# A tenth buffer for expert weights, and another order of flag read, last scatter and output store, in a top-4-of-32 expert layer

**Trace summary.** One profiled execution on the slowest core, in us unless ns is written; L12 is line 12 of the kernel. 1 busy time (PEld: TensorE's weight loads), 2 busy tenths in 40 slices (PEclk: granted clock), 3 DMA queues, 4 the chain that ended last, 5 costly groups with the idle time before them and its releaser, 6 DMA issues.

```text
span 1434.3 us, 20313 instructions
## 1 busy us (share of the span) xinstructions
PE 1306.6 (91%) x8265; PEld 716.6 (50%) x8265; DVE 498.3 (35%) x905; ACT 291.7 (20%) x603; POOL 69.6 (5%) x114
## 2 busy tenths in 40 slices
PE   6998998989899899999999989888998989888996
PEld 6857887877798543433433333333333333333332
DVE  5575454555753332412412232123221231213212
ACT  5534335433431111101100100011000100011000
POOL 0011123212000000000000000000000000000000
PEclk9999999999999999999999999999999999999998
DMA  9323333313267979999999999999999999999994
GB/s 289 118 100 108 119 125 112 119 60 118 60 234 250 394 282 429 428 427 428 429 427 429 429 427 430 428 429 429 427 430 427 429 430 427 430 428 427 430 427 194
DMA packets 69780, 464.73 MB, mean 324 GB/s; under 512 B 6206, under 2 KB 26392, under 8 KB 45016
## 3 DMA queue, kind: packets, MB, share of 16 engines
q1 hardware_dynamic: 69348, 461.71, 78.9%
q10 hardware_dynamic: 372, 2.18, 0.4%
HBM read 462.83 MB, written 1.05 MB: 323 GB/s over the span
## 4 chain that ended last, share of the span: by engine, by line
PE 58%; DMA 28%; DVE 9%; issue 1%; ACT 1%; POOL 1%; SPq 0%; DVEq 0%; POOLq 0%; ACTq 0%
DMA ring<-in_exp_w 27%; PE bank L897 18%; PE bank L920 10%; PE bank L580 4%; PE bank L768 3%; PE bank L480 3%; PE bank L481 3%; PE bank L482 3%; PE bank L495 2%; PE bank L496 2%; PE bank L497 2%; PE bank L778 2%; DVE EA L1385 2%; PE bank L866 2%; DVE x L1360 1%
## 5 line engine op out<-in xcount | busy, mean ns | idle before, releaser
L897 PE MATMUL bank<-ring,merged 128*64 128x512 f32 x1536 | 343.1, 594 | 32.9 <-DMA ring<-in_exp_w 32.9
L1360 DVE TENSOR_TENSOR x<-x,bank 128x512 f32<-128x512 f32 x132 | 84.4, 681 | 673.0 <-PE bank L866 673.0
L897 PEld LDWEIGHTS bank<-ring,merged 128*64 128x64 f32 x1536 | 110.6, 137 | 258.8 <-issue 220.7
L920 PE MATMUL bank<-ring,EA 128*64 128x512 f32 x768 | 171.5, 595 | 23.6 <-DVE EA L1399 23.6
L1448 ACT ACTIVATE A<-bank 128x512 f32<-128x512 f32 x90 | 52.4, 598 | 470.5 <-PE bank L897 448.2
L968 DVE TENSOR_TENSOR w_lo<-ring,w_hi 128x1024 fp32r<-128x1024 f32 x78 | 97.1, 1253 | 93.7 <-ACT w_hi L1448 93.7
L920 PEld LDWEIGHTS bank<-ring,EA 128*64 128x64 f32 x768 | 53.0, 137 | 139.4 <-issue 96.0
L1448 ACT ACTIVATE w_hi<-ring 128x1024 fp32r<-128x1024 f32 x78 | 82.0, 1061 | 109.5 <-PE bank L497 68.5
L480 PE MATMUL bank<-h_hi,w_hi 128*128 128x256 f32 x304 | 91.0, 299 | 1.1 <-DVE h_lo L1038 1.1
L481 PE MATMUL bank<-h_lo,w_hi 128*128 128x256 f32 x304 | 86.7, 285 | 0.0
L482 PE MATMUL bank<-h_hi,w_lo 128*128 128x256 f32 x304 | 86.6, 285 | 0.0
(11 more groups left out here) (261 smaller groups left out, 1378.5 us busy)
## 6 DMA issues: line engine op xcount, KB each, us to landing
ring<-in_exp_w SPq DMA_DIRECT2D x144, 2048.0 KB, 31.9
A<-in_exp_w SPq DMA_DIRECT2D x24, 2048.0 KB, 32.2
PY<-in_exp_w SPq DMA_DIRECT2D x23, 2048.0 KB, 30.8
ring<-in_w_in SPq DMA_DIRECT2D x39, 1024.0 KB, 5.3
ring<-in_w_branch SPq DMA_DIRECT2D x6, 1024.0 KB, 5.9
ring<-in_w_mem_kv SPq DMA_DIRECT2D x4, 1024.0 KB, 5.2
EA<-in_exp_w ACTq DMA_DIRECT2D x1, 2048.0 KB, 8.0
A<-in_w_out SPq DMA_DIRECT2D x1, 2048.0 KB, 8.1
```

The source lines that it names most:

```text
L897: ins = mm(bank[hs, :], xgT[:, j // 2, kc, j % 2 * CAP:(j % 2 + 1) * CAP], w[:, row * 2 * D + c * W:row * 2 * D + (c + 1) * W], start=(kc ...
L920: ins = mm(YB[hs, :], actT[:, (2 * c + s) * CAP:(2 * c + s + 1) * CAP], w[:, c * D + half * W:c * D + (half + 1) * W], start=(s + c == 0), ...
L1360: tt(x[:, t, s], x[:, t, s], (C0, C1)[half][:, :], ALU.add).then_inc(S("c_added"), 1)
```

**Timings so far.**

- time, median of 3 runs: 1434.51 us (1433.12 to 1436.62)
- the profiled execution's own time: 1436.31 us
- its span in the trace: 1434.3 us
- TensorE matmul busy: 1306.6 us (91%)
- VectorE busy: 498.3 us (35%)
- ScalarE busy: 291.7 us (20%)
- HBM read, whole span: 462.83 MB
- DMA share and rate, 600 to 1400 us: 1.01, 428 to 429 GB/s
- DMA share in the chain that ended last: 28%

**Task.**

```python
x = x + merged @ w_out                      # x: (256 tokens, 1024)
h = rms_norm(x, norm_ffn)
logits = h @ router_w + router_b            # 32 experts
top_val, top_idx = lax.top_k(logits, 4)
gate = softmax(top_val)
# for each expert e, on the tokens that chose it:
u   = h[tok] @ w1[e] + b1[e]               # w1: 32 x 1024 x 2048, float32
glu = minimum(u[:, :1024], 7); lin = clip(u[:, 1024:], -7, 7)
act = glu * sigmoid(1.702 * glu) * (lin + 1)
y   = (act @ w2[e] + b2[e]) * gate          # w2: 32 x 1024 x 1024, float32
out = x + segment_sum(y, tok)
```

**Patch.** The early place for weights gets a second piece (`AHEAD = 2`), in `EA[:, 0:4]`; what lived there (biases, router weights, ranks, gates, one-hot matrices) moves into tiles that are free by then (`ajunk`, `PY`, `rotb`, `const`, `gains`). The load of ring slot 7 (`PY`) then waits until the bias kept there has been transposed. The overflow flag is read between the first four experts and the loop over the rest. The last scatter is taken out of the rounds and done once behind them, into four banks, with four adds; the output is stored in four quarters, each when its add is done.

```diff
--- before.py
+++ after.py
@@ -151,7 +151,7 @@
 QUADS = E // GROUP
 HALVES = E + 2
 PAIRS_E = E // 2 + 1
-AHEAD = 1
+AHEAD = 2
 RUN1 = 2
 RUN2 = 4
 
@@ -317,7 +317,7 @@
 
 
         slots = [ring[:, s, :] for s in range(PIECES)] + [A1[:, 2:6, :].rearrange("p a b -> p (a b)"), PY[:, :]]
-        ahead = [EA[:, 4:8, :].rearrange("p a b -> p (a b)")]
+        ahead = [EA[:, 4:8, :].rearrange("p a b -> p (a b)"), EA[:, 0:4, :].rearrange("p a b -> p (a b)")]
 
         def piece_slot(j, s):
 
@@ -352,7 +352,8 @@
 
         family = {"mT": "hT", "nT": "hT", "kt": "vt", "bt": "vt", "lak": "lab", "lrb": "lab", "lrk": "lab", "lw": "lora",
                   "la": "lora", "lg": "lora", "ck": "qk", "cq": "qk", "aq": "qk", "ak": "qk", "av": "cv", "ckT": "qkT",
-                  "cqT": "qkT", "aqT": "qkT", "akT": "qkT", "bn": "gn", "gm": "gn", "gv": "gn"}
+                  "cqT": "qkT", "aqT": "qkT", "akT": "qkT", "bn": "gn", "gm": "gn", "gv": "gn",
+                  "iX": "iXT", "sY": "sR"}
         ledger, by_kind, in_bank = {}, {}, []
 
         def Filled(kind):
@@ -393,20 +394,17 @@
                 eng.wait_ge(S(name), value)
 
 
-        b1T, b1raw = EA[:, 1, 0:W], EA[:, 1, W:2 * W]
-        rw = EA[:, 2, 0:KC * E].rearrange("p (k e) -> p k e", e=E)
-        rank = EA[:, 2, 256:256 + 2 * (E + 2)].rearrange("p (t e) -> p t e", t=NT)
-        gate = EA[:, 2, 384:384 + 2 * (E + 2)].rearrange("p (t e) -> p t e", t=NT)
-        rbias = EA[:, 2, 512:512 + E]
-        lgt = EA[:, 2, 576:576 + 2 * E].rearrange("p (t e) -> p t e", t=NT)
-        sel = EA[:, 2, 640:640 + 2 * E].rearrange("p (t e) -> p t e", t=NT)
-        eqs = EA[:, 2, 704:704 + 2 * E].rearrange("p (t e) -> p t e", t=NT)
-        cnt = EA[:, 2, 768:768 + 2 * E].rearrange("p (t e) -> p t e", t=NT)
-        tie = EA[:, 2, 832:832 + 2 * E].rearrange("p (t e) -> p t e", t=NT)
-        zer = EA[:, 2, 896:896 + E]
-        G = EA[:, 3, 0:4 * CAP].rearrange("p (t c) -> p t c", t=NT)
-        Gw = EA[:, 0, 0:4 * CAP].rearrange("p (t c) -> p t c", t=NT)
-        GTw = EA[:, 3, 256:512]
+        b1T, b1raw = ajunk[:, :], PY[:, 0:W]
+        rw = rotb[:, :, :, :].rearrange("p a h k -> p (a h k)").rearrange("p (k e) -> p k e", e=E)
+        ranks_ = const[:, 1536:1536 + 2 * (E + 2)]
+        rank = ranks_.rearrange("p (t e) -> p t e", t=NT)
+        gate = const[:, 1664:1664 + 2 * (E + 2)].rearrange("p (t e) -> p t e", t=NT)
+        choice = gains[:, :, :].rearrange("p a b -> p (a b)")
+        rbias, zer = choice[:, 0:E], choice[:, 384:384 + E]
+        lgt, sel, eqs, cnt, tie = (choice[:, 64 * i:64 * i + 2 * E].rearrange("p (t e) -> p t e", t=NT) for i in range(1, 6))
+        Gw = const[:, 768:1024].rearrange("p (t c) -> p t c", t=NT)
+        G = const[:, 1024:1280].rearrange("p (t c) -> p t c", t=NT)
+        GTw = const[:, 1280:1536]
         xgT = merged[:, :, :].rearrange("p (b k) (e c) -> p b k (e c)", b=2, c=2 * CAP).rearrange("p b k (e c) -> p b (k e) c", c=2 * CAP)
         glu, sig = EA[:, 4, 0:W], EA[:, 4, W:2 * W]
         lin, actT = EA[:, 5, 0:W], EA[:, 5, W:2 * W]
@@ -875,8 +873,7 @@
 
             def expert(r, g, j):
 
-                k = r * E + GROUP * g + j
-                n = r * (E + 1) + GROUP * g + j
+                k = n = r * E + GROUP * g + j
                 gq = r * QUADS + g
 
                 reached(pe, "act_ready", k)
@@ -930,18 +927,23 @@
                     gather(r, 0, half - 2)
                 for j in range(GROUP):
                     expert(r, 0, j)
+                more = None
+                if isinstance(r, int):
+                    pe.wait_ge(S("flag_ready"), 1)
+                    more = pe.value_load(flagi[0:1, 0:1], min_val=0, max_val=1)
                 with pe.Fori(1, QUADS) as g:
                     for j in range(GROUP):
                         expert(r, g, j)
-                scatter(r * (E + 1) + E, 0)
-                scatter(r * (E + 1) + E, 1)
-
-            serve(0)
-            pe.wait_ge(S("flag_ready"), 1)
-            more = pe.value_load(flagi[0:1, 0:1], min_val=0, max_val=1)
+                return more
+
+            more = serve(0)
             with pe.If(more > 0):
                 with pe.Fori(1, T // CAP) as r:
                     serve(r)
+            pe.wait_ge(S("y_last"), 1)
+            for i, bank in enumerate((U0, U1, TU, GB)):
+                t, s = i // 2, (LO, HI)[i % 2]
+                mm(bank[:, :], GTw[s, t * P:(t + 1) * P], ysb[s, :], start=True, stop=True).then_inc(S("c_last"), 1)
 
 
         @block.vector
@@ -1341,7 +1343,7 @@
                     link(v.reciprocal(flag[:, t:t + 1], flag[:, t:t + 1]))
                     link(ts(gate[:, t, 0:E], gate[:, t, 0:E], flag[:, t:t + 1], None, ALU.mult))
                     v.tensor_copy(Gw[:, t, :].rearrange("p (h c) -> p h c", h=2)[:, :, 0:E], rep(gate[:, t, 0:E], 2)).then_inc(S("gate_ready"), 1)
-                v.tensor_reduce(flag[:, 3:4], EA[:, 2, 256:256 + 2 * (E + 2)], AX, ALU.max).then_inc(S("rmax_ready"), 1)
+                v.tensor_reduce(flag[:, 3:4], ranks_, AX, ALU.max).then_inc(S("rmax_ready"), 1)
                 dve.wait_ge(S("allmax_ready"), 1)
                 link(ts(flag[:, 1:2], flag[:, 0:1], float(CAP) - 0.5, None, ALU.is_gt))
                 v.tensor_copy(flagi[:, :], flag[:, 1:2]).then_inc(S("flag_ready"), 1)
@@ -1361,8 +1363,7 @@
 
             def expert(r, g, j):
                 e, gq = GROUP * g + j, r * QUADS + g
-                k = r * E + e
-                n = r * (E + 1) + e
+                k = n = r * E + e
 
                 def own(ins, i):
 
@@ -1404,12 +1405,10 @@
                 if not isinstance(r, int):
 
                     dve.wait_ge(S("Gw_ready"), r * E)
-                    ts(EA[:, 2, 256:256 + 2 * (E + 2)], EA[:, 2, 256:256 + 2 * (E + 2)], -float(CAP), None,
+                    ts(ranks_, ranks_, -float(CAP), None,
                        ALU.add).then_inc(S("rank_shifted"), 1)
                     dve.wait_ge(S("rank_shifted"), r)
 
-                    v.memset(ysb, 0.0).then_inc(S("y_evac"), 1)
-                    v.memset(GTw, 0.0).then_inc(S("gt_evac"), 1)
                     dve.wait_ge(S("xg_filled"), r * HALVES)
                     one_hot(0)
                 else:
@@ -1422,19 +1421,25 @@
                     dve.wait_ge(S("gate_turned"), 1)
                 for j in range(GROUP):
                     expert(r, 0, j)
+                more = None
+                if isinstance(r, int):
+                    dve.wait_ge(S("flag_ready"), 1)
+                    more = dve.value_load(flagi[0:1, 0:1], min_val=0, max_val=1)
                 with dve.Fori(1, QUADS) as g:
                     for j in range(GROUP):
                         expert(r, g, j)
-                for t in range(NT):
-                    add_back(r * (E + 1) + E, t)
-
-            serve(0)
-            dve.wait_ge(S("flag_ready"), 1)
-            more = dve.value_load(flagi[0:1, 0:1], min_val=0, max_val=1)
+                return more
+
+            more = serve(0)
             with dve.If(more > 0):
                 with dve.Fori(1, T // CAP) as r:
                     serve(r)
-            v.engine_nop().then_inc(S("all_added"), 1)
+            v.engine_nop().then_inc(S("x_last"), 1)
+            dve.wait_ge(S("x_last"), 1)
+            for i, bank in enumerate((U0, U1, TU, GB)):
+                t, s = i // 2, slice(i % 2 * W, (i % 2 + 1) * W)
+                dve.wait_ge(S("c_last"), i + 1)
+                tt(x[:, t, s], x[:, t, s], bank[:, :], ALU.add).then_inc(S("x_last"), 1)
 
 
         @block.scalar
@@ -1668,7 +1673,7 @@
                 act.wait_ge(S("top_ready"), t + 1)
                 a.activation(eqs[:, t, :], lgt[:, t, :], ACT.Exp, bias=small[:, t, 7:8]).then_inc(S("lexp_ready"), 1)
 
-            def expert(g, j, n):
+            def expert(g, j):
                 k = GROUP * g + j
                 for i, bank in enumerate((U0, U1)):
 
@@ -1682,7 +1687,7 @@
                 act.wait_ge(S("glu_ready"), k + 1)
                 a.activation(sig, glu, ACT.Sigmoid, scale=ALPHA).then_inc(S("sig_ready"), 1)
                 act.wait_ge(S("gt_filled"), k + 1)
-                act.wait_ge(S("c_filled"), 4 * n + 4)
+                act.wait_ge(S("c_filled"), 4 * k + 4)
                 copy(GTw, GB[:, 0:T]).then_inc(S("gt_evac"), 1)
                 products(act, g, j, 5)
                 copy(ysb, YB[:, :]).then_inc(S("y_evac"), 1)
@@ -1692,17 +1697,21 @@
                     act.wait_ge(S("gate_turned"), 1)
                     copy(GTw, GB[:, 0:T]).then_inc(S("gt_evac"), 1)
                 for j in range(GROUP):
-                    expert(r * QUADS, j, r * (E + 1) + j)
+                    expert(r * QUADS, j)
+                more = None
+                if isinstance(r, int):
+                    act.wait_ge(S("flag_ready"), 1)
+                    more = act.value_load(flagi[0:1, 0:1], min_val=0, max_val=1)
                 with act.Fori(1, QUADS) as g:
```

(23 more changed lines are left out.)

**Predicted.** The weight stream was taken to bound the kernel behind about 530 us. The end would shrink from 12.5 us to 2 + 3.1 + 0.2 + 2.5 = 7.8 us, giving 1429.5 us, range 1426.5 to 1433.0.

**Effect.** The edit hardly moved the run time (-0.43%).

| | before | after |
|---|---|---|
| time, median | 1435.14 us (1433.12 to 1437.22) | 1429.09 us (1428.33 to 1430.73) |
| ratio after / before | | 0.9957, 95% interval 0.9948 to 0.9966 |
| span of the profiled execution | 1434.3 us | 1427.2 us |
| TensorE matmul busy | 1306.6 us | 1302.8 us |
| HBM read | 462.83 MB | 462.83 MB |

The change takes off 6.05 us by the medians.

A forecast was written before the change was run, and what follows sets the result against it.

The forecast's parts named there:

- 12.5 us less 7.8 us: From ScalarE's last copy to the end: 5.7 + 2.7 + 4.1 = 12.5 us before, 7.8 us after, about 4.8 us less.
- The tenth slot is worth nothing: Weight stream of the experts: the extra slot is used once, piece i + 8 still waits for piece i; gain 0 us.
- The second early load finds room: Ahead of the experts: the load is asked for at about 407 us and the queue has room at 415 to 420 us.
- a stall of a weight transfer of the mixers: At 415 to 440 us: w_branch or w_in held up, 9 us, giving 1439 us; slower by over 0.3%: 0.05.
- ScalarE's branch costs 2 us: At the kernel's end: ScalarE's branch now stands before its last signal, charged at 2 us.
- Four matmul pairs and adds in 3.1 us: In the last scatter: four matmul pairs at 0.6 us in a row, adds behind them, 2.4 + 0.7 = 3.1 us.
- The last quarter lands in 2.5 us: At the final store: the last quarter of the output lands in about 2.5 us instead of 4.1.

**Why the prediction was right, and which step was mis-sized.**

The prediction was 1429.5 us, with all of the gain at the end of the kernel; the kernel takes 1429.1 us, 6.05 us less than before where 5.0 were forecast. That the two times lie only 0.4 us apart is in part luck: the kernel before had a median of 1434.51 us when the forecast was made and of 1435.14 us beside the changed one, and two errors in the sum, 1.7 us too much and 0.6 us too little, partly cancel. The sum itself, 12.5 us less 7.8 us, makes 4.7 us and not the 4.8 us written there, and the last 0.2 to 0.3 us to the forecast have no term. The main cause of the measured gain is the new end. From the end of ScalarE's last copy to the end of the span 12.9 us became 6.7 us. The changed kernel with its slot taken back took 1428.5 us, and the kernel before with the slot and the moved tiles alone took 1436.1 us, where the kernel before took 1434.6 us beside them (ratio 1.0009, 0.9997 to 1.0021: no gain, and not clear of noise).

**The tenth slot is worth nothing: right.** It was argued that the extra piece is loaded once, and that piece i + 8 still waits for piece i, so that the request behind the last hole of the queue comes when it came. From the first expert matmul to the last product with w2 it is 909.12 us before and 909.52 us after. With the slot taken back it is 909.43 us. The queue, which had run nearly without a pause from 512 to 528 us, starts about 3 us later and is empty again at 526 to 528 us (share 0.03).

**The second early load finds room: right.** The queue's share at 415 to 420 us went from 0.31 to 0.93, and TensorE stayed busy without a gap from 415 to 440 us. The way in which the change could have been slower, a stall of a weight transfer of the mixers, did not occur.

**ScalarE's branch costs 2 us: wrong.** The changed kernel has ScalarE's branch ahead of its signal for the last scatter, and the prediction charged 2 us for it. That was the mis-sized term: from the end of ScalarE's last copy to TensorE's first matmul of the scatter it is 0.28 us. With its flag read early, ScalarE goes through the branch while its last copy still runs; the small copy that signals TensorE begins 0.02 us behind it. The pieces of the chain of waits of the changed kernel (start us, us, what; ACTq is ScalarE's sequencer):

```profile
1419.88 0.04 ACT const L1453
1419.92 0.03 issue
1419.95 0.04 ACTq L1705
1419.99 0.03 issue
1420.02 0.05 ACTq L1711
1420.07 0.43 issue
1420.50 0.21 ACT negh L1453
1420.71 0.04 issue
```

The lines L1705 (end of the loop) and L1711 (the branch) are that control flow, done at 1420.07 us, and the copy lasts to 1420.48 us. What is left of the 2 us is the signalling copy and the step to TensorE, 0.28 us. With the flag read put back behind the loop, ScalarE waited 0.82 us there. Why a branch cost 1.8 us on VectorE (below) and nothing here stays open; the prediction took the two for alike.

**Four matmul pairs and adds in 3.1 us: too small.** The prediction added four pairs of matmuls at 0.6 us and one add of 0.7 us. It is 3.71 us. The first add begins 1.23 us behind the first matmul (1.16 us in the kernel before), and the four adds then run back to back in 2.48 us: all eight matmul instructions take 1.99 us, so VectorE sets the pace and not TensorE.

**The last quarter lands in 2.5 us: near.** The quarters landed in 2.0 to 2.3 us, median 2.2 us, where the whole output took 4.1 us. With the output stored at once the end was 1.7 us longer, and the kernel took 1430.5 us.

The Trainium skill, in "DMA: Bandwidth & Descriptors", section "Anatomy of one DMA — SWDGE (gpsimd) path", fits a transfer to 2.0 us and its bytes at 436 GB/s, for another queue than this one; that makes an estimate of 2.6 us for a quarter and 4.4 us for the whole. The measured 2.2 and 4.1 us are a little less and agree in their difference.

**Where the 6.2 us of the end come from.** Undone one at a time in the changed kernel, by one trace each: four banks instead of two 2.1 us, quarters instead of one store 1.7 us, the early flag read 0.8 us. The medians show the first two (1430.5 us for each, against 1429.1 us) and not the third (1428.2 us). In the kernel before, the second half of the scatter was slowed by a lower clock too (below), so part of the banks' share is clock. The remaining 1.6 us are what is left, not a measurement of their own. They fit the branch: 1.80 us leave VectorE's end (next), and the way from ScalarE's copy to TensorE's first matmul of the scatter is 0.23 us longer than before. In the kernel before, 2.66 us passed between VectorE's last add and the store; with the flag read early and all else as it was, 1.80 us still passed for the branch and the empty instruction that signals behind it, and the time did not change clearly (ratio 0.9997, 0.9988 to 1.0006). In the changed kernel VectorE has the branch behind it before the last scatter arrives (it idles 7.5 us ahead of its last adds), and the store is issued as soon as the last add ends. So moving the adds behind the branch was worth more than moving the read of the flag.

The Trainium skill, in "Runtime: NRT & Kernel Launch", section "Instruction fetch mechanics", says that a taken branch whose target is outside of the loaded code forces a fetch before the engine goes on. The trace of the kernel before shows 24 KB moved in that gap, which would fit. But the changed kernel also moves 24 KB in the two microseconds around ScalarE's branch, and nothing waits there; that a fetch makes the 1.8 us is argued, not shown.

**The 1.3 us ahead of the experts.** The spans differ by 7.1 us and not 6.2 us, mostly since the profiled execution of the changed kernel reached its first expert matmul 1.3 us earlier. Over eight traces that point lies between 501.5 and 505.1 us, with the slot at 501.5 to 505.1 us and without it at 503.6 to 504.5 us. The second early load did not make it: the lead was there at 397 us, where the sync engine asks for the next weights of the mixers at 397.72 us before and at 396.37 us after, ahead of the second early load at about 406 us. By the traces it arose at 62 to 66 us: there the granted clock was 0.57 in the kernel before and 1.00 in the changed one, and a ScalarE instruction that waits for TensorE began 1.56 us later in the kernel before, after one that had begun 0.26 us later. That fall of the clock stands in all three traces without the slot and in one of the five with it, and does not put the eight in order by itself; the medians show no gain by the slot. Why it comes in one execution and not in another stays open.

**What to carry to other kernels.**

A buffer that is filled once and then left out of the rotation only widens the pause of the queue before the first reused slot comes free: ask which request ends the last pause, and whether the change moves that one. At the end of a kernel, control flow belongs where its engine waits anyway: put the last work behind the branch, since a branch behind the last work, with its signal, was 1.8 us in plain sight, and a register read 0.8 us. A tail of matmul, add and store gets shorter by giving each its own bank, so that the adds run back to back, and by storing each part as its add ends.

**What the runs showed of the hardware that was not expected.**

- A short wait in the last scatter can cost twice. With two banks in the changed kernel TensorE idled for 1.44 us, the granted clock fell from 1.00 to 0.50 (2.4 to 1.2 GHz), and the same four matmul instructions took 2.08 us instead of 1.13 us. In the kernel before, an idle time of 1.37 us made it 1.84 us; with the slot and the moved tiles alone, the same 1.37 us left it at 1.13 us (first line: the kernel before; second: with slot and moved tiles):

```profile
1423.92 1.84 PE L866 MATMUL bank<-const,EA 64*128 64x512 f32 x4 [1.37 <-DVE x L1360]
```

```profile
1424.71 1.13 PE L864 MATMUL bank<-const 64*128 64x512 f32 x4 [1.37 <-DVE x L1358]
```

- The same kind of branch over the further rounds cost 1.80 us behind VectorE's last add and nothing that showed behind ScalarE's last copy, which lasts 0.60 us. The 1.80 us include the empty instruction that gives the signal.
- From issue to landing a store of 256 KB took 2.0 to 2.3 us, and one of 1 MB 4.0 to 4.4 us.
